# Idle products on PE ahead of three waits, and ScalarE's transfers issued at other places, in a one-core decoder kernel

## The chip, the cores and the metric

The kernel runs on one core of a Trainium2 chip. The number that counts is the device time of one execution in microseconds. Before the change three runs gave 1988.98, 1989.26 and 1990.42 us; the median is 1989.26 us.

## The reference

One inference step of a small decoder trunk, for a prompt of 256 tokens and for 8 samples of 8 tokens each, 320 tokens in all, everything in 32-bit floats. Layer 0 is gated linear attention (GLA) followed by a mixture of experts; a projection then makes keys, values and forget gates from the residual stream; layer 1 is attention with a forget gate over these and over 1024 cached positions per sample, again followed by a mixture of experts.

```python
# each layer: modulate, mixer, residual + norm, modulate, experts, residual + norm
u = x * (1 + sc_a) + sh_a
out, s_T = _gla_mixer(u, s0, ...)            # layer 0; layer 1: _fox_mixer(u, ctx, ...)
x = _layer_norm(ALPHA * x + (1 + g_a) * out, ln_g[l, 0], ln_b[l, 0])
u = x * (1 + sc_m) + sh_m
y = _moe(u, ...)                             # 64 experts, 8 per token, and a shared one
x = _layer_norm(ALPHA * x + (1 + g_m) * y, ln_g[l, 1], ln_b[l, 1])
# routing: the 4 best of 8 groups by the sum of their two best scores, then the 8 best experts
s = sigmoid(xf @ w_router); sb = s + router_bias
w = s[chosen] / sum(s[chosen]) * 2.5
y = sum over chosen experts of w * (silu(x @ w_gate[e]) * (x @ w_up[e])) @ w_down[e]
# GLA, per chunk: S <- S * exp(b_last) + k^T v, for the prompt from zero, for each sample from state_gla
```

## The kernel before

Each engine has a program of its own in written order; semaphores tie them together. SyncE issues the large weight transfers, GpSimd the gathers and scatters of token rows and the stores of the modulation vectors, ScalarE all smaller transfers: modulation vectors, norm weights, GLA states, router weights, outputs. An engine that issues a transfer goes on when its queue has taken it; if the queue doesn't take it, everything behind it on that engine waits.

**Weights.** `ring` in SBUF holds 9 units of 1 MB. In the expert stages three slots of three units hold one expert each: gate and up weights (2 MB) and down weights (1 MB). SyncE loads expert e+3 into a slot as soon as PE has finished with expert e there.

**GLA stage (layer 0).** The loop at L1163 on ScalarE, with its counterparts at L1639 (VectorE) and L2281 (PE), goes over three token tiles t = 0, 1 (prompt) and 2 (all samples). ScalarE takes the exponentials (L1167 to L1171), copies a gate projection out of PSUM (`w_in_out`, L1121), copies the transposed queries (L1179, L1188), and later takes squares and a root for the RMS norm (L1208, L1211). PE computes the attention product L2309 only after the copy L1188. Between these steps PE works off the products of the modulation vectors (`ada`, L2204), each on 2 MB of weights. The eight sample states, 512 KB each, are used in tile 2 only. At t = 0 ScalarE issues five of them (L1174, `load_state` at L1159), directly ahead of its copies for that tile; the other three follow at t = 1 behind the store of the prompt's state (L1202). A state goes as 128 partitions by 4 heads of 1 KB.

**Front of the experts (`moe_front`).** PE multiplies by the router weights and runs one `ada`. VectorE chooses the experts (`choose`, L1714 to L1745). PE waits for that at L2399, turns the choice round (L2401), counts (L2405), ranks (L2407, L2410), and waits at L2412 for VectorE, which sorts 320 tokens per expert into lists of up to 64 (`list_rows`, L1750 and L1751, eight rounds). PE turns the lists (L2415), VectorE makes row numbers of them, GpSimd gathers the rows of the first three experts (L887), and PE waits at L2500 for the numbers and in `rows` for the first gather.

**Experts.** For each expert PE multiplies by gate and up (`gate_up`, L2456), turns the next expert's gathered rows (L2448), waits for ScalarE's Silu (L1282) and VectorE's product (L1872), turns the hidden values (L2463) and multiplies by the down weights (L2468). ScalarE copies the result out (L1276) one expert later. A step `i` is three experts; steps `SHARED_FROM` = 7 to 15 have a part of the shared expert ahead of them, and the work of these steps is written out rather than looped.

**ScalarE's transfers in the expert stage.** In layer 0, ahead of step 7, ScalarE loads the modulation of the key/value projection (`load_modulation(2, 1, "kv")`, L1299: four transfers, 1.6 MB in all) and the last columns of its weights (L1300), which go in 1024 pieces of 32 bytes. In step 7 it stores the weights of the sample tokens (L1306, 2 KB), in step 8 it waits for that store and reads them back rearranged (L1309, L1310). `load_gate` (L1313) brings a gate vector and two norm vectors, four transfers and 1.8 MB, ahead of step 16. VectorE needs the rearranged weights at expert 43, and the modulation and norm vectors at experts 50 and 51 (`fold_norm`, L1911).

## Time and profile before

| | |
|---|---|
| profiled execution, time | 1986.65 us |
| its span | 1985.1 us |
| median of the three timed runs | 1989.26 us |
| PE busy | 1612.7 us, 81% |
| PE weight loads | 987.1 us, 50% |
| VectorE, ScalarE, GpSimd busy | 628.3, 278.6, 334.1 us |
| data moved | 674.03 MB, mean 340 GB/s |
| mean granted PE clock | 0.934 of full |
| experts of layer 0 and 1, first hidden transpose to that of expert 59 | 514.9 and 495.1 us |

The profile cuts the span in pieces and gives for each the busy time of every engine, the clock that PE was granted (1.00 is 2.4 GHz, 0.50 is 1.2 GHz), the busy share of the 16 DMA engines, and the rate. A timeline row is a start, a duration, the engine, the line, the operation and the number of instructions that were merged in it; in square brackets stands how long the engine had been idle, and what ended it.
### The profile page before, as it was taken

How to read it: one execution, taken by the hardware profiler on the slowest of the kernel's cores; microseconds unless marked ns; L12 is line 12 of the kernel's file. 1: busy time of each engine (PE TensorE's matmuls, PEld its weight loads, DVE VectorE, ACT ScalarE, POOL GpSimd, SP SyncE). 2: the span in 40 equal slices, each digit the busy share in tenths (PEclk: the TensorE clock that was granted, in tenths of full speed). 3: DMA queues.
4: the chain of work that ended last, by engine and by line, in shares of the span. 5: the costliest groups of instructions: out<-in, count | busy, mean ns of one | idle time of the engine just before them, and what ended most of it. 6: DMA issues, size and time to landing. Idle time of an engine off the chain costs nothing. (4 is left out here: it accounts for less than half of the span.)

```text
span 1985.1 us, 32240 instructions
## 1 busy us (share of the span) xinstructions
PE 1612.7 (81%) x12465; PEld 987.1 (50%) x12466; DVE 628.3 (32%) x1718; ACT 278.6 (14%) x609; POOL 334.1 (17%) x411
## 2 busy tenths in 40 slices
PE   6997989587768998777799877786887899887775
PEld 4455655354434555443466655544544555544442
DVE  1112246511403332221421244447213233321225
ACT  0221221011001111010012122211010111110110
POOL 3000100122212222221000100000222222222220
PEclk8998999799989999998889898887999999999997
DMA  9479874699998999997844399995899999999965
GB/s 348 185 266 358 311 290 159 264 424 423 424 353 318 394 422 421 412 422 317 367 146 177 106 376 369 372 362 201 341 424 423 409 420 405 422 419 407 410 273 242
DMA packets 113861, 674.03 MB, mean 340 GB/s; under 512 B 26679, under 2 KB 39095, under 8 KB 73300
## 3 DMA queue, kind: packets, MB, share of 16 engines
q1 hardware_dynamic: 66736, 571.24, 71.5%
q10 hardware_dynamic: 21236, 54.92, 7.7%
q0 software_dynamic: 25776, 46.27, 6.4%
q8 instruction: 82, 1.34, 0.3%
q14 instruction: 31, 0.25, 0.0%
HBM read 651.03 MB, written 46.94 MB: 352 GB/s over the span
## 5 line engine op out<-in xcount | busy, mean ns | idle before, releaser
L2456 PE MATMUL bank<-ring,work 128*64 128x256 f32 x4128 | 483.4, 387 | 94.2 <-DMA ring<-in_exp_w 91.1
L2456 PEld LDWEIGHTS bank<-ring,work 128*64 128x64 f32 x4128 | 328.2, 139 | 285.6 <-issue 101.2
L2468 PE MATMUL bank<-ring,work 128*64 128x512 f32 x1032 | 254.6, 611 | 63.7 <-DVE work L1874 60.4
L887 POOL DMA_INDIRECT work<-u_d,work x128 | 130.9, 1023 | 784.0 <-DVE work L1842 460.4
L1842 DVE COPY work<-work 128x1 int32<-128x1 int32 (+1 forms) x128 | 19.3, 153 | 661.9 <-ACT work L1282 661.1
L2182 PE MATMUL bank<-ring,uT 128*128 128x512 f32 (+1 forms) x768 | 219.3, 500 | 3.2 <-DMA ring<-in_fox_w_o 2.3
L2182 PEld LDWEIGHTS bank<-ring,uT 128*128 128x128 f32 (+1 forms) x768 | 104.8, 168 | 112.0 <-issue 98.7
L894 POOL DMA_INDIRECT pair_d<-work x128 | 132.4, 1035 | 116.0 <-issue 68.6
L2468 PEld LDWEIGHTS bank<-ring,work 128*64 128x64 f32 x1032 | 74.5, 138 | 153.1 <-issue 148.8
L1276 ACT COPY work<-bank 128x512 f32<-128x512 f32 x128 | 75.0, 586 | 399.7 <-PE bank L2468 370.9
L2448 PE MATMUL bank<-ident,work 128*128 128x128 f32 x516 | 97.5, 312 | 11.9 <-DMA work<-u_d,work 11.9
L1282 ACT ACTIVATE work<-bank 128x128 f32<-128x128 f32 x128 | 35.5, 277 | 506.5 <-PE bank L2456 506.5
L2448 PEld LDWEIGHTS bank<-ident,work 128*128 128x128 f32 x516 | 72.5, 209 | 62.3 <-issue 62.3
L1839 DVE COPY work<-bank 128x512 f32<-128x512 f32 x128 | 87.1, 681 | 1.3 <-PE bank L2448 1.3
L2463 PE MATMUL bank<-ident,work 128*128 128x128 f32 x129 | 42.7, 331 | 41.4 <-DVE work L1872 32.4
L2600 PE MATMUL bank<-uT,ring 128*128 128x320 f32 x256 | 73.0, 448 | 0.0
L2204 PE MATMUL bank<-ring,cT 128*32 128x128 f32 x1792 | 63.8, 304 | 9.4 <-DMA ring<-in_ada_w 8.4
L2204 PEld LDWEIGHTS bank<-ring,cT 128*32 128x32 f32 x1792 | 55.4, 123 | 17.9 <-DMA ring<-in_ada_w 10.0
L2600 PEld LDWEIGHTS bank<-uT,ring 128*128 128x128 f32 x256 | 50.4, 198 | 22.2 <-issue 3.2
L1874 DVE COPY work<-bank 128x128 f32<-128x128 f32 x128 | 37.3, 291 | 54.3 <-PE bank L2463 54.3
L869 POOL DMA_DIRECT2D mod_d<-ada_out x24 | 17.2, 716 | 210.1 <-DVEq L1512 205.4
L2463 PEld LDWEIGHTS bank<-ident,work 128*128 128x128 f32 x129 | 18.0, 139 | 66.7 <-DVE work L1872 65.5
(372 smaller groups left out, 1515.1 us busy)
## 6 DMA issues: line engine op xcount, KB each, us to landing
ring<-in_exp_w SPq DMA_DIRECT2D x128, 2048.0 KB, 21.1
ring<-in_exp_w SPq DMA_DIRECT2D x128, 1024.0 KB, 20.4
ring<-in_ada_w SPq DMA_DIRECT2D x24, 2048.0 KB, 11.7
ring<-in_cache_k SPq DMA_DIRECT2D x64, 512.0 KB, 14.5
ring<-in_cache_v SPq DMA_DIRECT2D x64, 512.0 KB, 15.9
ring<-in_gla_w_in SPq DMA_DIRECT2D x6, 2048.0 KB, 17.3
ring<-pair_d ACTq DMA_DIRECT2D x6, 2048.0 KB, 21.9
ring<-in_kv_w_mod SPq DMA_DIRECT2D x4, 2048.0 KB, 10.6
```

Of the source, the lines that this page charges most:

```text
L887: pool.indirect_dma_start(out=xg[:, s, :], out_offset=None, in_=u_d, in_offset=bass.IndirectOffsetOnAxis(ap=xi[:, s:s + 1], axis=0), bound ...
L894: pool.indirect_dma_start(out=pair_d, out_offset=bass.IndirectOffsetOnAxis(ap=yi[:, s:s + 1], axis=0), in_=y_sb[:, s, :], in_offset=None, ...
L1276: act.copy(y_sb[:, s, :], psum[3 + s][:, :]).then_inc(sem("y_ready"), 1)
L1839: dve.tensor_copy(xT[:, s, :], psum[3 + s][:, :]).then_inc(sem("xT_ready"), 1)
L1874: dve.tensor_copy(hT[:, s, :], psum[s][:, 2 * P:3 * P]).then_inc(sem("hT_ready"), 1)
L2182: ins = mm(out, uT[:, c, t0:t0 + r], ring_pair(unit)[:, c, cols], start=(c == 0), stop=(c == KT - 1), skip_group_check=(t == ST))
L2204: ins = mm(psum[ada_banks(n).bank(n)][32 * i:32 * i + 32, 0:P], cT[:, c, :], ring_pair(unit)[:, c, i * P:(i + 1) * P], start=(c == 0), sto ...
L2448: ins = pe.transpose(psum[3 + s][:, j * P:(j + 1) * P], xg[:, s, j:512:4], ident[:, :])
L2456: ins = mm(psum[s][64 * c:64 * c + 64, 0:2 * P].rearrange("p (a n) -> p a n", a=2), xT[:, s, j * P + 64 * half:j * P + 64 * half + 64], gu ...
L2463: pe.transpose(psum[s][:, 2 * P:3 * P], hs[:, s, :], ident[:, :]).then_inc(event, 1)
L2468: ins = mm(psum[3 + s][64 * c:64 * c + 64, :], hT[:, s, 64 * f:64 * f + 64], w[:, f, c * 512:(c + 1) * 512], start=(f == 0), stop=(f == 1) ...
L2600: ins = mm(psum[lin.bank(job)][:, 0:TOK], ring_pair(unit)[:, c, i * P:(i + 1) * P], uT[:, c, :], start=(c == 0), stop=(c == KT - 1))
```

## The change

A function `idle_products(n)` is added. It multiplies the 128x128 identity by itself n times into a PSUM bank that is overwritten later; no other engine reads the result or waits for it. PE runs 8 of these ahead of the wait for the choice, 26 ahead of the wait for the lists, and 22 ahead of the wait for the row numbers, in both layers. The transfers of ScalarE are issued at other places: of the five states of tile 0 two go at the end of tile 0 and three behind the query copies of tile 1; the key/value modulation goes in step 7, one vector behind each of its experts, behind the store of the sample weights; the wait for that store and the read back go from step 8 to step 11; the four transfers of `load_gate` go in step 16, ahead of its first, second and third expert. VectorE's `fold_norm` goes from experts 50 and 51 to 53 and 54.

```diff
@@ ScalarE, GLA tiles @@
                 if t == 0:
                     wait(act, "la_ready", 3)
-                    for b in range(5):
-                        load_state(b)
                 w_in_out(GLA_FIRST, t)
...
                 act.copy(diag, src).then_inc(signal("qdT_ready"), 1)
+                if t == 1:
+                    for b in range(2, 5):
+                        load_state(b)
...
                 if t < ST:
                     w_in_out(GLA_FIRST + 1, t)
+                if t == 0:
+                    for b in range(2):
+                        load_state(b)
@@ ScalarE, experts @@
-                if l == 0:
-                    wait(act, "weighed", 1)
-                    load_modulation(2, 1, "kv")
-                    act.dma_start(w_small[:, :, 0:FH], W["kv_w_rest"][0]...).then_inc(sem("router_loaded"), 16)
+                def load_next(s):
+                    if s == 0:
+                        load_mod(2, mscale, "scale_kv", 1, sem("mod_loaded"))
+                    elif s == 1:
+                        load_mod(2, mshift, "shift_kv", 1, sem("mod_loaded"))
+                    else:
+                        act.dma_start(w_small[:, :, 0:FH], W["kv_w_rest"][0]...).then_inc(sem("router_loaded"), 16)
                 for i in range(SHARED_FROM, SHARED_TO):
                     shared_part(l, *shared_step(i))
                     if i == SHARED_FROM:
...
-                    elif i == SHARED_FROM + 1:
+                    elif i == SHARED_FROM + 4:
                         act.wait_ge(sem("w8_stored"), 16 * (l + 1))
                         act.dma_start(w8_halves[:, :], w8_d).then_inc(sem("w8_halved"), 16)
                     for s in range(3):
                         one(i * 3 + s, s, 0)
-                load_gate(2 * l + 1)
-                with act.Fori(SHARED_TO, 20) as i:
+                        if i == SHARED_FROM and l == 0:
+                            load_next(s)
+                for s in range(3):
+                    if s == 0:
+                        load_mod(2 * l + 1, mgate, "gate_m", l, sem("gate_loaded"))
+                    else:
+                        w = (W["ln_g"], W["ln_b"])[s - 1]
+                        act.dma_start(ln[:, s - 1, :], row(w[l, 1], D)).then_inc(sem("gate_loaded"), 16)
+                    one(SHARED_TO * 3 + s, s, 0)
+                with act.Fori(SHARED_TO + 1, 20) as i:
@@ VectorE, experts @@
-                    elif e in (50, 51) and l == 0:
-                        fold_norm(1, 2, e - 50)
+                    elif e in (53, 54) and l == 0:
+                        fold_norm(1, 2, e - 53)
@@ PE @@
+            def idle_products(n):
+                for _ in range(n):
+                    mm(psum[1][:, 0:P], ident[:, :], ident[:, :], start=True, stop=True)
...
                 ada(FRONT_ADA[l])
+                idle_products(8)
                 wait(pe, "chosen", l + 1)
...
+                idle_products(26)
                 wait(pe, "tab2_ready", l + 1)
...
+                late.wait_freed(pe, FRONT_ADA[l])
+                idle_products(22)
                 wait(pe, "index_ready", l + 1)
-                late.wait_freed(pe, FRONT_ADA[l])
                 rows(0, 0, 0, fresh=True)
```

On PE, in the front of layer 0, the program before has the `ada` products (first row), the steps on the choice, and the first expert's rows and weights:

```order
L2204 MATMUL bank<-ring,cT 32x128 x32
L2401 MATMUL bank<-ident,work 64x128 x2
L2401 MATMUL bank<-ident,work 64x64
L2405 MATMUL bank<-work,ones 128x64 x3
L2407 MATMUL bank<-mscale,before 64x320
L2410 MATMUL bank<-before,mscale 128x64 x2
L2410 MATMUL bank<-before,mscale 64x64
L2415 MATMUL bank<-ident,mshift 128x64
L2448 MATMUL bank<-ident,work 128x128 x4
```

In the changed program the same place reads as follows; the lines have other numbers, and L2398 is the added product.

```order
L2220 MATMUL bank<-ring,cT 32x128 x32
L2398 MATMUL bank<-ident 128x128 x8
L2423 MATMUL bank<-ident,work 64x128 x2
L2423 MATMUL bank<-ident,work 64x64
L2427 MATMUL bank<-work,ones 128x64 x3
L2429 MATMUL bank<-mscale,before 64x320
L2432 MATMUL bank<-before,mscale 128x64 x2
L2432 MATMUL bank<-before,mscale 64x64
L2398 MATMUL bank<-ident 128x128 x26
L2438 MATMUL bank<-ident,mshift 128x64
L2398 MATMUL bank<-ident 128x128 x22
L2471 MATMUL bank<-ident,work 128x128 x4
```

Three groups of products were added; nothing else on PE moved.

On ScalarE, at the first GLA tile, the program before issues five states between the exponentials and the copies:

```order
L1170 ACTIVATE mscale<-bank 128x4x2
L1160 DMA work<-in_state_gla 128x4x256 x2
L1160 DMA mgate<-in_state_gla 128x4x256
L1160 DMA ln<-in_state_gla 128x4x256 x2
L1121 COPY work<-bank 128x512
L1179 COPY mshift<-bank 128x512
L1188 COPY work<-bank 128x8x64
```

In the changed program the second tile, from its query copies on, reads:

```order
L1177 COPY mshift<-bank 128x512
L1186 COPY work<-bank 128x8x64
L1160 DMA mgate<-in_state_gla 128x4x256
L1160 DMA ln<-in_state_gla 128x4x256 x2
L1203 DMA out_gla_prompt<-mscale 128x4x256
L1160 DMA work<-in_state_gla 128x4x256 x3
L1209 ACTIVATE mshift,stat<-bank 128x256 x4
```

The first tile has no transfer left ahead of its copies, and seven now follow each other in the second tile.

On ScalarE, at step 7 of layer 0, the program before has the modulation ahead of the Silu of the shared expert (L1257) and the store (L1306):

```order
L1049 DMA mscale<-mod_d 128x1024
L1050 DMA mscale<-mod_d 64x1x1024
L1049 DMA mshift<-mod_d 128x1024
L1050 DMA mshift<-mod_d 64x1x1024
L1300 DMA w_small<-in_kv_w_rest 128x8x8
L1257 ACTIVATE work<-bank 128x256
L1306 DMA w_d<-w 64x8
L1276 COPY work<-bank 128x512
```

In the changed program (L1261 is the Silu, L1314 the store, L1280 and L1286 an expert's copy and Silu):

```order
L1261 ACTIVATE work<-bank 128x256
L1314 DMA w_d<-w 64x8
L1280 COPY work<-bank 128x512
L1286 ACTIVATE work<-bank 128x128
L1049 DMA mscale<-mod_d 128x1024
L1050 DMA mscale<-mod_d 64x1x1024
L1280 COPY work<-bank 128x512
L1286 ACTIVATE work<-bank 128x128
L1049 DMA mshift<-mod_d 128x1024
L1050 DMA mshift<-mod_d 64x1x1024
```

The store is now the first transfer of the stage on this queue, and at most two follow each other.

## Rows read from the trace of the kernel before

**Rows 1.** Windows: start:end, us, busy of PE, PEld, DVE, ACT, POOL, clock, DMA share, GB/s
```profile
539.93:895.39 355.46, 287.79 (x1918) 169.62 (x1918) 100.05 (x316) 38.57 (x91) 80.52 (x78) 0.95 0.96 392
1561.82:1896.53 334.71, 284.58 (x1917) 168.65 (x1917) 93.07 (x310) 38.76 (x91) 80.37 (x78) 0.99 1.00 412
380.52:539.93 159.41, 130.60 (x901) 75.71 (x901) 39.55 (x137) 17.24 (x40) 39.84 (x39) 1.00 1.01 419
```

**Rows 2.** Timeline, ScalarE and its queue: start, duration, work, [idle before <-releaser]
```profile
155.61 0.60 ACTq L1160 DMA_DIRECT2D mgate<-in_state_gla  x1
156.23 16.97 ACTq L1160 DMA_DIRECT2D ln<-in_state_gla  x2
173.25 0.58 ACT L1121 COPY work<-bank 128x512 f32<-128x512 f32 x1 [17.05 <-issue]
```

**Rows 3.** Timeline, PE, around the first three instructions after the wait
```profile
174.99 2.08 PE L2309 MATMUL bank<-mshift,mgate 128*128 128x128 f32 x8 [9.97 <-ACT work L1188]
177.00 3.64 PE L2204 MATMUL bank<-ring,cT 128*32 128x128 f32 x64
...
213.52 1.16 PE L2309 MATMUL bank<-mshift,mgate 128*128 128x128 f32 x8
214.61 1.95 PE L2204 MATMUL bank<-ring,cT 128*32 128x128 f32 x64
```

**Rows 4.** Windows: the stretch before the later loads
```profile
200.00:215.00 15.00, 15.00 (x168) 9.48 (x163) 3.54 (x7) 4.50 (x8) 1.37 (x2) 1.00 0.50 167
```

**Rows 5.** Timeline, ScalarE queue, first GLA tiles, the last three states
```profile
230.97 7.67 ACTq L1160 DMA_DIRECT2D work<-in_state_gla  x3
```

**Rows 6.** Timeline, ScalarE and its queue, layer 0, from expert 20
```profile
549.82 10.53 ACTq L1306 DMA_DIRECT2D w_d<-w  x1
599.32 0.58 ACT L1276 COPY work<-bank 128x512 f32<-128x512 f32 x1 [18.18 <-DMA w_d<-w]
```

**Rows 7.** Timeline, PE, same stretch
```profile
561.65 0.47 PE L2463 MATMUL bank<-ident,work 128*128 128x128 f32 x1 [7.59 <-DVE work L1872]
600.53 0.47 PE L2463 MATMUL bank<-ident,work 128*128 128x128 f32 x1 [15.51 <-DVE work L1872]
```

**Rows 8.** Windows: the second wait
```profile
590.00:600.00 10.00, 0.00 (x0) 0.00 (x0) 0.00 (x0) 0.68 (x2) 0.00 (x0) 0.50 0.45 192
```

**Rows 9.** DMA issues: store of the weights, layer 0 and 1, KB, us to landing
```profile
w_d<-w ACTq DMA_DIRECT2D x1, 2.0 KB, 49.1
...
w_d<-w ACTq DMA_DIRECT2D x1, 2.0 KB, 6.8
```

**Rows 10.** Timeline, PE, front of layer 0, and first expert of layer 1
```profile
344.31 3.64 PE L2204 MATMUL bank<-ring,cT 128*32 128x128 f32 x64
351.37 0.80 PE L2401 MATMUL bank<-ident,work 128*64 128x128 f32 x3 [3.41 <-DVE work L1745]
365.23 0.36 PE L2415 MATMUL bank<-ident,mshift 64*128 64x64 f32 x1 [8.71 <-DVE mshift L1755]
371.51 1.10 PE L2448 MATMUL bank<-ident,work 128*128 128x128 f32 x4 [5.92 <-DMA work<-u_d,work]
373.47 6.29 PE L2456 MATMUL bank<-ring,work 128*64 128x256 f32 x32 [0.86 <-DVE work L1839]
390.01 3.65 PE L2456 MATMUL bank<-ring,work 128*64 128x256 f32 x32
...
1394.80 5.92 PE L2456 MATMUL bank<-ring,work 128*64 128x256 f32 x32 [0.86 <-DVE work L1839]
```

**Rows 11.** Windows: clock in the front of layer 0
```profile
348.00:350.00 2.00, 0.00 (x0) 0.00 (x0) 1.83 (x7) 0.00 (x0) 0.00 (x0) 0.98 0.63 131
352.00:378.00 26.00, 10.52 (x42) 6.45 (x43) 18.60 (x41) 1.70 (x2) 3.95 (x4) 0.50 0.58 222
378.00:380.00 2.00, 2.00 (x15) 1.08 (x13) 0.00 (x0) 0.19 (x1) 0.00 (x0) 0.80 0.00 0
```

**Rows 12.** Timeline, PE, layer 0, expert 49
```profile
804.13 6.00 PE L2456 MATMUL bank<-ring,work 128*64 128x256 f32 x32 [5.48 <-DMA ring<-in_exp_w]
```

4 lines of the change are left out of this document (2 added, 2 removed).

## The prediction

> **What bounds the kernel now.** I read the windows by stage first, to see which resource is full where. Between the hidden transposes of expert 0 and expert 20 of layer 0 the DMA engines are full, 1.01 at 419 GB/s, and PE is busy for 131 of 159 us: the experts are bound by their weights [rows 1]. The same holds for experts 20 to 59 of layer 1: share 1.00, 412 GB/s, 334.7 us. Layer 0 needs 355.5 us for the same 39 experts at a share of 0.96, with slightly more bytes. So 20.8 us separate two stages that run the same program, and the DMA engines rest in the slower one. Elsewhere PE bounds or, in the fronts, a chain of waits.
>
> The timelines of ScalarE and PE then say why. In the first GLA tile the third state is taken by the queue in 0.60 us, but the last two hold ScalarE for 16.97 us [rows 2]. The copy behind them comes late, PE stands 9.97 us for it, and its next two groups run at half clock [rows 3]. In the experts of layer 0 the issue of a 2 KB store takes 10.53 us, and later ScalarE waits 18.18 us for that store to land [rows 6]; PE stands 7.59 and 15.51 us behind these [rows 7], and in one stretch of 10 us the DMA engines are only 45% busy, as no slot is freed [rows 8]. Last, in the fronts, PE waits 3.41, 8.71 and 5.92 us and then does its first expert in 6.29 us instead of 3.65 [rows 10].
>
> **Part 1, the states.** With no transfer ahead of the copies of tile 0, the copy L1188 follows its input at once, and the 9.97 us go. So does the cold clock behind them: L2309 takes 1.16 instead of 2.08 us and the `ada` 1.95 instead of 3.64 [rows 3], together 2.61. That is 12.6 us, and PE is the engine that everything waits for here. What is late next is a weight load: 1.5 MB of states now fall into tile 1. The window before has the DMA engines half idle for 15 us [rows 4], which is 15 x 0.50 x 0.42 MB/us = 3.2 MB of room, so I take back only 1 us. The two states at the end of tile 0 cost ScalarE two short issues (0.60 each, [rows 2]) where it waits for PE anyway. The danger is the queue: at tile 1 three states are followed, some 18 us later, by a store and three more, and these already hold ScalarE for 7.67 us before [rows 5]. That wait is hidden now, almost to the microsecond, behind PE's products. If the queue isn't empty by then, it grows: by nothing, or by as much again, 7.7 us. I take nothing, as the DMA engines have the room. Part 1: -11.6, between -4 and -12.6.
>
> **Part 2, the transfers among the experts.** The store now enters an empty queue. Layer 1 shows that case: the store lands after 6.8 us there, against 49.1 us in layer 0 [rows 9], and its wait is now four steps, not one, behind it. Both stalls of ScalarE go. The modulation follows in pairs, one expert apart, where the third of a row of issues cost 0.60 us [rows 2]; the 1024 small pieces come last, and the next transfer on the queue is some ten experts later. The gain isn't the 23 us that PE stood, since the stage is bound by DMA. Layer 0 moves 355.46 us x 392 GB/s = 139.3 MB; at the 412 GB/s of layer 1 this is 338.2 us, 17.3 less. Lower bound: only the hole of [rows 8] and one like it behind it is closed, 2 x 0.5 x 10 = 10 us. Upper bound: the 419 GB/s of the first experts [rows 1], 332.5 us, 23 less. I take 17.3, as layer 1 is the same program without the two stalls.
>
> Spreading the gate vector and the norms cures one stop: expert 49 waits 5.48 us for weights and then runs at 6.00 instead of 3.65 us [rows 12, 10]. But the 1.8 MB have to be moved in any case, 4.3 us at 420 GB/s, and the queue of weights stays full meanwhile. I count 0, with 2 us per layer as the other end. VectorE's `fold_norm` at experts 53 and 54 waits for them, three experts behind their last issue; behind it there are `hT` copies that PE needs, so a late landing would cost, but three experts are 3 x 334.7 / 39 = 25.7 us.
>
> The Trainium skill ("Trainium Kernel Development and Optimization", Key Constraints) says that transfers issued by SP, ACT and POOL run on the same 16 DMA engines, and that spreading them over issuing engines saves only issue time. By that rule moving transfers about gains nothing in a stage whose DMA engines are full; it is rival 3 below. The trace agrees for most of the stage but not for the hole of [rows 8]. Another page, "DMA: Bandwidth & Descriptors", Queues, rings and completion order, says that each DMA engine changes between its queues packet by packet; by that rule 1024 pieces of 32 bytes each wait for a large weight packet, which fits 49.1 us for the 2 KB behind them [rows 9], and would leave the sum as it is.
>
> **Part 3, the idle products.** One is two matrix records of 128x128 by 128, the form of L2309, where eight records (four products) take 2.08 us at half clock and 1.16 us at full [rows 3]: 0.52 and 0.29 with the tail, and, as the end of a run hides its latency, some 0.47 and 0.26 in a long run. So 8 cost 2.1 to 3.8 us against a wait of 3.41, 26 cost 6.8 to 12.2 against 8.71, and 22 cost 5.7 to 10.3 against 5.92. At full clock all three fit; at half clock none does, and PE would be late by 0.4, 3.5 and 4.4 us, 8.3 per layer. The clock decides, and it is half from 352 to 378 us [rows 11].
>
> The first 8 start at 347.95, when the clock has just risen to full (0.98 from 348 to 350, [rows 11]), behind 3.64 us of `ada` at half clock [rows 10]. It fell while PE stood for 3.41 us. The 26 start either at full clock or at half; in the second case they lift it in the same way after about 4 us, and are done in 4 + 17.5 x 0.26 = 8.5 us: in time. Then PE stands for 2 to 4 us again, and the 22 probably start at half clock. Expert 0 shows a slower rise: from 373.47 to about 378.8 (0.80 over 378 to 380), 5.3 us [rows 10, 11]. With 3.7 to 5.3 us to the rise the 22 take 7.3 to 8.1 us, 1.4 to 2.2 later than the first gather; if the clock held, 5.7 and no delay. What comes back: the first expert in 3.65 instead of 6.29 us (5.92 in layer 1), which is 2.64 and 2.27; of the 1.10 us of its row transposes I estimate 0.4 off, by the halves of L2309; and I estimate 0.7 in the steps on the choice if they run at full clock, as VectorE waits for PE no longer than that there: 3.6 per layer. Less 1.4: 2.2 per layer, 4.4 for both. It counts in full although the weights bound the stage, since no transfer runs from 378 to 380 (DMA 0.00, [rows 11]): the slots are full and the next load waits for the end of that expert. Bounds per layer: +3.6 with no delay; -8.3 with the clock half throughout.
>
> **The sum.** 11.6 + 17.3 + 4.4 = 33.3 us off the profiled 1986.65: 1953.3. The median of the timed runs lies 2.6 above the profiled time, so I predict 1956 us.
>
> **The rivals.**
> 1. *The queue of the states isn't empty at tile 1.* Speaks for it: seven transfers now follow each other there, and 7.67 us are lost on four [rows 5]. Against: 18 us lie between, with half idle DMA engines ahead. Price 7.7: about 1964 us.
> 2. *The products never lift the clock, or only at their end.* For it: 26 us at 0.50 in which PE did small work [rows 11]. Against: `ada` and the first expert did lift it. Then 2 x 8.3 = 16.6 are lost and 4.4 not gained: 1977 us.
> 3. *Bytes are bytes:* the stage is bound by DMA, and the stalls in layer 0 only used slack. For it: a share of 0.96 already. Then of part 2 only the difference of 0.96 to 1.00 less the extra 1.4 MB at the lower bound comes, 10 us: 1963 us.
> 4. *Slower than before: every lone issue now waits as the long ones did.* Place: ScalarE between a Silu and the copy of the last expert's result. The change has 13 issues there (5 in step 7 of layer 0, 4 in step 16 of each layer). If each took the 8.5 us of a blocked state (16.97 / 2, [rows 2]) and PE stood for the part above the 3 us that ScalarE has to spare, 13 x 5.5 = 72 us would be lost, and 33 - 72 = 39 us slower: 2028. It decides against the change from 5.6 us per issue. Against it: the third issue in a row took 0.60.
>
> **How the numbers follow.** Forecast 60%: 1956, by itself 1950 to 1962. Rival 1: 14%; rival 3: 10%; rival 2: 11%; rival 4: 2%; the rest, 3%, is small mishaps that eat most of the gain. The range holds the forecast, rivals 1 and 3 and the upper bound of part 2: 1946 to 1968. A measurement of this kernel tells 0.2%, 4 us, from no change. All but rival 4 and half of the rest lie far below 1985: faster 96%, same 1.5%, slower 2.5%.
>
> **What would show it.** Part 1: L2309 behind tile 0 starts within 1 us of the `ada` before it, at full clock; ScalarE's issues at tile 1 hold it no longer than 8 us. Part 2: experts 20 to 59 of layer 0 take 336 to 342 us, the store lands within 10 us, no stop of ScalarE above 5 us behind its queue. Part 3: the first expert takes about 3.7 us in both layers, and the first row transposes begin 1 to 2 us after the gather has landed. The forecast is wrong if experts 20 to 59 of layer 0 still take over 346 us, if PE stands over 4 us anywhere between 160 and 260 us, or if the clock is half at the first expert.

## The result and the profile after

Four runs of the changed kernel gave 1967.49, 1968.41, 1972.60 and 1975.73 us, median 1970.5; the kernel before beside them 1989.1. The ratio is 0.9913, with a 95% interval of 0.9893 to 0.9934: the change takes 0.9% off, clear of the noise but less than 2%. The prediction was 1956, with a range up to 1968: the sign was right, the size was not, and the time lies outside the range. The profiled execution took 1967.49 us, 14.2 more than the 1953.3 that the sum gave.

I cut both traces at the same instructions of PE and compare stretch by stretch (us):

| stretch | before | changed | difference | forecast |
|---|---|---|---|---|
| start to the first attention product (L2309/L2325), tile 0 | 165.02 | 164.33 | -0.7 | 0 |
| from there to that of tile 1 | 48.50 | 39.80 | -8.7 | part 1: -12.6 |
| from there to the norm behind tile 2 | 76.70 | 80.85 | +4.2 | part 1: +1 |
| to the last transposes ahead of `moe_front` | 50.59 | 50.18 | -0.4 | 0 |
| to the hidden transpose of expert 0, layer 0 | 39.71 | 35.82 | -3.9 | part 3: -2.2 |
| experts 0 to 20 | 159.41 | 159.73 | +0.3 | 0 |
| experts 20 to 59 | 355.46 | 348.05 | -7.4 | part 2: -17.3 |
| to the last transposes in layer 1 | 467.33 | 465.35 | -2.0 | 0 |
| to expert 0, layer 1 | 38.76 | 37.76 | -1.0 | part 3: -2.2 |
| experts 0 to 20, and 20 to 59 | 495.05 | 495.61 | +0.6 | 0 |

Up to the last transposes 5.65 us came of the 11.6 of part 1, so 6.0 are missing; part 2 is short by 9.9; the rest is 1.7 better. 6.0 + 9.9 - 1.7 is the 14.2.

**GLA tiles.** PE's timeline of the changed kernel (start, duration, line, [idle before <-releaser]) where rows of before stand in [rows 3], and last the `ada` of tile 1 in the kernel before that answers to the third row:

```profile
164.33 1.16 PE L2325 MATMUL bank<-mshift,mgate 128*128 128x128 f32 x8
167.79 3.56 PE L2220 MATMUL bank<-ring,cT 128*32 128x128 f32 x64 [2.30 <-DMA ring<-in_ada_w]
...
216.10 3.40 PE L2220 MATMUL bank<-ring,cT 128*32 128x128 f32 x64 [3.35 <-DMA ring<-in_ada_w]
...
222.96 1.95 PE L2204 MATMUL bank<-ring,cT 128*32 128x128 f32 x64 [0.82 <-DMA ring<-in_ada_w]
```

The 9.97 us of waiting are gone, and the attention product runs at full clock. But the next `ada` waits 2.30 us for its own weights, which the long wait had covered, and runs at half clock. In tile 1 a wait for weights grows from 0.82 to 3.35 us, and the `ada` behind it needs 3.40 us instead of 1.95. ScalarE's queue is quiet, as forecast:

```profile
189.93 1.43 ACTq L1160 DMA_DIRECT2D work<-in_state_gla  x2
202.59 0.37 ACTq L1160 DMA_DIRECT2D mgate<-in_state_gla  x1
203.00 1.08 ACTq L1160 DMA_DIRECT2D ln<-in_state_gla  x2
225.59 7.72 ACTq L1160 DMA_DIRECT2D work<-in_state_gla  x3
```

The last row is the 7.67 of [rows 5], unchanged.

**Experts.** The windows of experts 20 to 59, layer 0 and layer 1 (columns as in [rows 1]), and then PE at expert 24 of layer 0:

```profile
530.71:878.76 348.05, 289.25 (x1918) 171.37 (x1918) 100.07 (x316) 38.83 (x91) 80.52 (x78) 0.98 0.99 403
1542.02:1877.48 335.46, 286.46 (x1918) 170.18 (x1918) 93.11 (x310) 38.83 (x91) 80.35 (x78) 0.99 1.00 411
...
561.48 0.44 PE L2458 MATMUL bank<-ident,work 128*128 128x128 f32 x2
565.91 6.02 PE L2479 MATMUL bank<-ring,work 128*64 128x256 f32 x32 [3.99 <-DMA ring<-in_exp_w]
```

The waits of 7.59 and 15.51 us [rows 7] are gone, and so is the hole in the DMA share: it is 0.99. Yet the rate is 403 GB/s, not the 412 that I had carried over from layer 1. No issue holds ScalarE for more than 0.7 us in this stage: the store is taken at once and lands after 7 us (two stores, one per layer).

```profile
540.59 0.50 ACTq L1314 DMA_DIRECT2D w_d<-w  x1
544.26 0.37 ACTq L1049 DMA_DIRECT2D mscale<-mod_d  x1
544.67 0.65 ACTq L1050 DMA_DIRECT2D mscale<-mod_d  x1
...
DMA to landing us min/median/max: 6.9/7.0/7.1
```

**Fronts.** PE from the last transposes to the first rows in layer 0, and the end of the same chain in layer 1, with two windows of its clock (the third number from the right):

```profile
339.68 2.05 PE L2398 MATMUL bank<-ident 128*128 128x128 f32 x16
344.93 0.58 PE L2423 MATMUL bank<-ident,work 128*64 128x128 f32 x3 [3.20 <-DVE work L1761]
349.80 8.85 PE L2398 MATMUL bank<-ident 128*128 128x128 f32 x52
358.58 0.27 PE L2438 MATMUL bank<-ident,mshift 64*128 64x64 f32 x1
358.78 5.18 PE L2398 MATMUL bank<-ident 128*128 128x128 f32 x44
364.97 0.72 PE L2471 MATMUL bank<-ident,work 128*128 128x128 f32 x4 [1.01 <-DMA work<-u_d,work]
366.55 3.67 PE L2479 MATMUL bank<-ring,work 128*64 128x256 f32 x32 [0.86 <-DVE work L1855]
...
346.00:354.00 8.00, 8.00 (x32) 6.56 (x32) 7.11 (x17) 1.27 (x1) 0.00 (x0) 0.50 0.97 407
356.00:366.00 10.00, 8.68 (x73) 8.13 (x71) 8.66 (x20) 0.00 (x0) 3.94 (x4) 1.00 0.12 34
...
1374.17 0.72 PE L2471 MATMUL bank<-ident,work 128*128 128x128 f32 x4 [0.92 <-DMA work<-u_d,work]
1375.74 5.36 PE L2479 MATMUL bank<-ring,work 128*64 128x256 f32 x32 [0.86 <-DVE work L1855]
```

This is one trace; the fronts of others went another way, see the account of part 3 below. Here, in layer 0, the 8 products end 3.20 us early and the clock falls behind that stop, as it did before the change; the 26 start at half clock, it rises while they run, and they end just as the lists are ready. The 22 run at full clock throughout, are not late, and the first expert takes 3.67 instead of 6.29 us. In layer 1 the products do their work too, but the clock falls once more just as the first expert begins: 5.36 us.

### The profile page after: what moved, and what is told of

Read it like the earlier page. It is cut to its first block and busy times, and to the rows that moved or that the text cites. A ratio compares the mean times of both kernels' runs of the same rounds, so it can differ in the third digit from the quotient of the medians.

```text
span 1965.7 us, 32677 instructions
## 1 busy us (share of the span) xinstructions
PE 1637.0 (83%) x12689; PEld 1016.6 (52%) x12690; DVE 628.3 (32%) x1718; ACT 279.1 (14%) x609; POOL 334.1 (17%) x411
## 5 line engine op out<-in xcount | busy, mean ns | idle before, releaser
L1280 ACT COPY work<-bank 128x512 f32<-128x512 f32 x128 | 75.1, 587 | 368.3 <-PE bank L2491 367.7
L1286 ACT ACTIVATE work<-bank 128x128 f32<-128x128 f32 x128 | 35.6, 278 | 527.7 <-PE bank L2479 527.7
L2471 PEld LDWEIGHTS bank<-ident,work 128*128 128x128 f32 x516 | 72.1, 209 | 52.3 <-issue 52.3
L2220 PE MATMUL bank<-ring,cT 128*32 128x128 f32 x1792 | 62.0, 298 | 13.7 <-DMA ring<-in_ada_w 12.6
L2486 PE MATMUL bank<-ident,work 128*128 128x128 f32 x129 | 42.4, 329 | 18.6 <-DVE work L1888 9.7
L1525 DVE TENSOR_TENSOR ada_out<-bank,ada_bias 128x128 f32<-128x128 f32 x28 | 8.2, 292 | 136.2 <-PE bank L2220 130.1
## 6 DMA issues: line engine op xcount, KB each, us to landing
ring<-in_ada_w SPq DMA_DIRECT2D x24, 2048.0 KB, 11.2
```

The lines of the kernel that those rows point to most:

```text
L1280: act.copy(y_sb[:, s, :], psum[3 + s][:, :]).then_inc(sem("y_ready"), 1)
L2220: ins = mm(psum[ada_banks(n).bank(n)][32 * i:32 * i + 32, 0:P], cT[:, c, :], ring_pair(unit)[:, c, i * P:(i + 1) * P], start=(c == 0), sto ...
L2471: ins = pe.transpose(psum[3 + s][:, j * P:(j + 1) * P], xg[:, s, j:512:4], ident[:, :])
L2486: pe.transpose(psum[s][:, 2 * P:3 * P], hs[:, s, :], ident[:, :]).then_inc(event, 1)
```

## Experiments

All edits start from the changed kernel unless it is said otherwise. The number that decides is most often the length of a stretch in the profiled execution, because single runs scatter. Over all twenty traces experts 0 to 20 of layer 0 lie within 0.9 us and experts 20 to 59 of layer 1 within 2.6, while whole runs of one kernel lie up to 19 us apart.

### Each part by itself

These four take the diff shown ahead of the prediction apart: before with the products only (`d1_products`), with the states' new places only (`d2_states`), with the new places among the experts only (`d3_experts`), and the changed kernel without `idle_products` (`d4_no_products`).

> The kernel before with the 8, 26 and 22 products alone, all transfers where they were. Theory A (the parts are separate, each worth what the two traces show at its place: 3.9 us in the front of layer 0 and 1.0 in that of layer 1): 4.9 us less than before, about 1984. Theory B (the products are what makes the changed kernel scatter by 8 us from run to run, since they let the clock fall or not): a scatter of over 5 us between runs here too, and none in a kernel without them. My prediction had 4.4 less.

> The kernel before with the states of GLA alone issued at the other places. Theory A: 5.7 us less than before (what the front transposes of layer 0 show between the two traces), about 1983.5; the wait of 9.97 us is gone, and two new ones of 2.3 and 3.4 us for modulation weights stand in tile 0 and 1. The prediction had 11.6 less, 1977.5. Rival: the gain at the front is lost again by GLA's later states, under 3 us less.

> The kernel before with the transfers among the experts alone at the other places, fold_norm at experts 53 and 54 with them. Theory A: experts 20 to 59 of layer 0 take 7.4 us less, 348.0, and those of layer 1 0.8 more; about 1982.5. The prediction had 17.3 less, 1972. Rival (the products and states disturb this stage in the changed kernel, through the clock or the phase of the slots): experts 20 to 59 of layer 0 here take 338 to 342 us.

> The changed kernel without any of its 8, 26 and 22 products. Theory A: slower than the changed kernel by 4.9 us, about 1975. Theory B: its runs lie within 2 us of each other, where those of the changed kernel lie within 8. Rival: within 2 us of the changed kernel's median, as the weights bound the experts anyway and what the first expert wins is lost again behind it.

| kernel | median, us | ratio to before, 95% | tile 0 to 1 | tile 1 to norm | front L0 | experts 20-59 L0 | front L1 |
|---|---|---|---|---|---|---|---|
| products only | 1981.3 | 0.9965 [0.9951, 0.9978] | 46.6 | 78.1 | 35.6 | 357.3 | 37.8 |
| states only | 1985.8 | 0.9986 [0.9969, 1.0003] | 39.0 | 81.6 | 39.1 | 357.3 | 38.6 |
| experts only | 1980.6 | 0.9956 [0.9942, 0.9970] | 48.3 | 77.2 | 39.2 | 348.2 | 38.7 |
| without products | 1976.4 | 0.9941 [0.9924, 0.9959] | 38.7 | 82.6 | 39.8 | 347.4 | 38.8 |

(Front: from the last transposes to the hidden transpose of expert 0.) Each part moves its own stretch, and every other one lies within 2.5 us of the kernel before, so the parts are separate as theory A has it; the three gains of the ratios, 0.35, 0.14 and 0.44%, add up to 0.93%, as the whole change has 0.87%. Taken singly, the sizes in whole runs agree less well. The products gave 7.7 us where theory A had 4.9. The states alone gave 3.2 us where it had 5.7, and their interval includes 1: up to the last transposes ahead of `moe_front` the trace has 6.0 us less than before, but at its end no gain is left (1986.70 us against 1986.65). It went in later stretches that differ by as much between any two traces, so the whole runs can't show what the states are worth. The rival for the experts falls: alone, too, the transfers bring 7 us and not 17. Theory B on the scatter falls as well: with the products alone the runs lie 7.2 us apart, but with the states alone 12.3. `d4_no_products` stayed within 1.7 us, but that was four runs; where the scatter is from stays open, though part of it lies ahead of all edits (the first attention product comes between 162.1 and 169.6 us in the twenty traces, its own wait left out).

### What takes part 1's gain back

```diff
                 if t == 0:
                     wait(act, "la_ready", 3)
+                if t == 1:
+                    for b in range(2, 5):
+                        load_state(b)
                 w_in_out(GLA_FIRST, t)
...
                 act.copy(diag, src).then_inc(signal("qdT_ready"), 1)
-                if t == 1:
-                    for b in range(2, 5):
-                        load_state(b)
```

> The changed kernel with the three states of tile 1 issued 6.6 us earlier, behind the exponentials, into a stretch where the DMA engines run empty (28% busy from 200 to 205 us), rather than behind the copy of the queries. Theory A (the wait of 3.4 to 4.2 us for modulation weights in tile 1, and the half clock behind it, come from these states being moved at the same time as those weights): that wait falls under 1 us and the ada behind it takes 1.95 us; from the attention product of tile 1 to the norm behind tile 2 77 us instead of 81 to 82; 4 to 5 us less, 1966. Rival B (the weights are late by themselves, since PE now comes 9.5 us earlier): the wait stays at 3 to 4 us, and the stretch at 81.

The windows of the changed kernel (200 to 210 us), then those of this one with its PE row:

```profile
200.00:205.00 5.00, 5.00 (x83) 3.87 (x82) 0.98 (x2) 1.66 (x3) 0.09 (x1) 1.00 0.28 80
205.00:210.00 5.00, 5.00 (x80) 4.36 (x79) 0.98 (x2) 0.00 (x0) 1.28 (x2) 1.00 1.11 391
```

```profile
198.00:203.00 5.00, 5.00 (x81) 3.63 (x80) 0.98 (x2) 1.66 (x3) 0.00 (x0) 1.00 1.03 338
...
211.96 1.96 PE L2220 MATMUL bank<-ring,cT 128*32 128x128 f32 x64 [0.83 <-DMA ring<-in_ada_w]
```

In the changed kernel the DMA engines are nearly empty until 204 us, as no slot is free for weights; then the weights of two `ada` and three states are issued within 5 us of each other. Issued 8 us earlier, counted from the attention product of tile 1, the states fill the empty stretch, the wait shrinks from 3.35 to 0.83 us, as long as before the change, the `ada` behind it runs at full clock, and tile 1 to the norm takes 78.2 us instead of 80.9. That is theory A. The edit was part of four more kernels below: 78.0, 78.3, 77.0 and, in the last, 82.0. The wait was 0.53 to 0.82 us in the first three and 1.74 in the last, against 3.34 to 4.16 in the twelve traces that have the new places without this edit. In the last, `c4_states_kv_last`, the clock fell behind that wait and again behind one of 1.06 us for ScalarE, so that the product there took 6.57 us instead of 3.67. Its third state was not taken at once (rows of ScalarE's queue):

```profile
196.50 1.14 ACTq L1160 DMA_DIRECT2D ln<-in_state_gla  x1
...
197.68 5.10 ACTq L1160 DMA_DIRECT2D ln<-in_state_gla  x1
```

But it wasn't in `s2_states_early` (3.65 us) and `c2_states_products` (3.09 us) either, which kept the gain; what set the last kernel apart stays open. The median of `s2_states_early` was 1964.5, ratio 0.9889 [0.9858, 0.9919]. The 2.0 us wait for weights in tile 0 stayed.

### What the key/value transfers cost among the experts

First the 1024 pieces of 32 bytes, then the modulation left out. (PE reads the columns in their new order; that line of the edit isn't shown.)

```diff
-                        act.dma_start(w_small[:, :, 0:FH], W["kv_w_rest"][0].rearrange("p (c n) -> p c n", c=KT))
+                        flat = w_small.rearrange("p c n -> p (c n)")
+                        act.dma_start(flat[:, 0:KT * FH], W["kv_w_rest"][0])
```

> The changed kernel, with the last columns of the key/value weights (32 KB) loaded in 128 pieces of 256 bytes instead of 1024 pieces of 32 bytes; the values and products are the same. Theory A (the 1024 pieces take turns with the weights' packets and hold them up from expert 25 to 30): experts 20 to 59 of layer 0 take 3 to 4 us less than the changed kernel's 348.1, so 344 to 345, and experts 24 to 30 take 54 to 55 us instead of 57.6. Rival B (tiny pieces cost nothing that shows): 347.5 to 348.5, and experts 24 to 30 stay at 57 to 58.

Measured: 349.0 us for experts 20 to 59 and 57.6 for 24 to 30. The tiny pieces cost this stage nothing that shows: rival B. They only take longer themselves, 46.6 us to land against 20.8 in 128 pieces. The Trainium skill ("DMA: Bandwidth & Descriptors", Why small descriptors are slow) says that every packet and every descriptor carries a fixed overhead. The runs don't contradict that; for 32 KB it is too little to be seen in the length of the stage.

```diff
-                    if s == 0:
-                        load_mod(2, mscale, "scale_kv", 1, sem("mod_loaded"))
+                    if s == 0:
+                        one_column(mscale, "scale_kv", sem("mod_loaded"))
...
+                    act.copy(dst[:, 0, :].rearrange("p (a b) -> p a b", a=8), ones[:, :].unsqueeze(1).to_broadcast([P, 8, P]))
```

> As the run before, and the four transfers of the key/value modulation (1.57 MB) are left out: ScalarE fills their buffers with ones instead (so the modulation of that stage is left out of the result). Theory A (all that layer 0's experts take above layer 1's, 12.6 us, comes from these transfers: 3.8 for the bytes, the rest from how they hold up the queue of weights): experts 20 to 59 take 335.5 to 337 us, and experts 20 to 24 take 35.5 instead of 42.0. Rival B (the bytes count, no more: 1.57 MB by 0.412 MB per us): 3.8 us less than the run before. Rival C (something else in layer 0 is slower, as the shape of the experts' lists): over 340 us.

This kernel has the 128 pieces of the last one. Without the four transfers: 339.0 us, and 35.6 for experts 20 to 24, exactly layer 1's. The queues' shares show how (packets, MB, share of the 16 engines), first from 551 to 561 us in the changed kernel, then in this one:

```profile
q1 hardware_dynamic: 241, 2.45, 65.3%
q10 hardware_dynamic: 206, 0.73, 20.9%
q0 software_dynamic: 218, 0.38, 13.1%
```

```profile
q1 hardware_dynamic: 351, 3.64, 87.4%
q0 software_dynamic: 260, 0.50, 13.0%
```

In both the engines are full (the shares add up to 99 and 100%). But with three queues they move 3.56 MB in 10 us, with two 4.14. The weights get 3.75 MB per 100% of share instead of 4.16, and ScalarE's queue gets 3.5. So a byte of modulation costs more than a byte, and the bytes beside it become dearer. The whole run took 2088.8 us: the missing modulation spoils layer 1's routing (behind its expert 59 the trace has 219 us instead of 88), and only layer 0 is read here, and in the run after it.

Over all traces with the transfers in place experts 20 to 59 of layer 0 took 348.0 us (nine, 347.2 to 349.0), and over the seven without them there 339.8 (339.0 to 341.3): 8.2 us for 1.57 MB, whose bytes alone are 3.8 us at 412 GB/s.

```diff
-    act.dma_start(dst[:, 0, :], dram(mod_d, at, [[0, P], [1, D]]))
+    act.dma_start(dst[:, 0, :], W["x_prompt"].rearrange("b t d -> (b t) d")[0:P, :])
```

(The load for the 64 sample tokens is changed in the same way; the semaphores are left out here.)

> The changed kernel, with the key/value modulation's four transfers reading 128 and 64 different rows of the prompt instead of the same row again and again (same bytes, same pieces of 4 KB, same places; the modulation is left out of the result by that). Without these transfers experts 20 to 59 of layer 0 took 339.0 us, with them 348 to 349. Theory A (the 10 us are the bytes, 3.8, and the loss from three queues taking turns, whatever they read): 347 to 349.5 again. Rival B (reading one row 128 times is slow in itself): 342 to 344, the bytes alone.

346.1 us, 1.1 below the lowest of the nine and 2.0 below their mean, between the two theories. By this one trace, reading one row 128 times costs about 2 us of the 8.2; 3.8 are bytes; some 2.4 are left for the three queues sharing the engines, of which no run shows the price apart.

```diff
-                        if i == SHARED_FROM and l == 0:
-                            load_next(s)
+                        if i == SHARED_FROM and l == 0 and s == 0:
+                            for n in range(3):
+                                load_next(n)
...
+                load_gate(2 * l + 1)
+                with act.Fori(SHARED_TO, 20) as i:
```

> The changed kernel, but the transfers among the experts go in a row again: the key/value modulation and the weights' last columns all behind expert 21 (behind the store, as in the changed kernel), the gate and norm vectors all four ahead of expert 48. Theory A (what counts is that the store goes first, and the bytes; the spread itself is worth nothing): experts 20 to 59 of layer 0 take 347 to 350 us, as in the changed kernel (348.1), those of layer 1 334 to 336.5. Rival B (the spread saves, as ScalarE is held by a row of issues): over 352 in layer 0. Rival C (the spread costs, since each lone transfer makes a stop of its own): 345 or less in layer 0, and experts 45 to 59 take 124 us instead of 126.7.

Burst or spread, the experts take the same: 347.8 and 334.7 us, median 1970.6. All five issues of the key/value burst were taken in 0.37 to 0.65 us each. So were the five in the kernel before, 0.34 to 0.63 us; what was held for the 10.53 us of [rows 6] was the store, the sixth. With the store ahead of the burst the stage is as short as with the transfers spread: its place is what counts. Whether it was the sixth place or the pieces ahead of it that held the store there, no run shows, as none puts it behind the modulation without them.

### Can the transfers go elsewhere?

```diff
-                        if i == SHARED_FROM and l == 0:
-                            load_next(s)
...
                 for e in range(60, 64):
                     one(e, e % 3, 0)
+                    if l == 0 and e < NE - 1:
+                        load_next(e - 60)
@@ VectorE @@
-                    elif e in (53, 54) and l == 0:
-                        fold_norm(1, 2, e - 53)
...
                 rows_returned(NE - 1, 0)
+                if l == 0:
+                    fold_norm(1, 2, 0)
+                    fold_norm(1, 2, 1)
```

> The changed kernel, with the key/value modulation and the last columns loaded behind experts 60, 61 and 62 instead of 21, 22 and 23, and fold_norm behind expert 63 instead of at 53 and 54. There the DMA engines are 22 to 61% busy for 10 us. Theory A (the transfers cost 10 us where the DMA engines are full, and little where they are not): experts 20 to 59 take 338 to 340 us; the stretch from expert 59 to the last front transposes of layer 1 grows by 0 to 3 us from 465.4; in all 6 to 10 us less than the changed kernel, 1961 to 1965. Rival B (the six vector operations of fold_norm, some 6 us, fall on the path between the experts and the projection): no gain.

The first half of theory A came, the second didn't: 339.9 us for experts 20 to 59, but 476.5 from expert 59 to layer 1 (changed kernel: 465.4), 1977.9 in all. PE's waits from 870 to 960 us (us in total, times, longest) have a new one, for `fold_norm`:

```profile
PE bank L2480 <- DVE work L1944: 9.1, 1, 9.1
```

The next kernel puts `fold_norm` behind the overflow experts; the one after it loads behind expert 63 as well:

```diff
@@ VectorE, k2_fold_late and k3_kv_last @@
             for n in OVER_ADA:
                 add_ada(n)
+            fold_norm(1, 2, 0)
+            fold_norm(1, 2, 1)
             combine(0, 2)
@@ ScalarE, k3_kv_last @@
                 y_out(NE - 1, 0, stored_before(NE - 1, 0, 0))
+                if l == 0:
+                    for n in range(3):
+                        load_next(n)
```

> As the run that loads the key/value modulation behind experts 60 to 62, but fold_norm stands behind the overflow experts and the last ada, where VectorE waits some 9 us for gathered pairs, and no longer directly behind expert 63. That run won 8.8 us among experts 20 to 59 and lost 11 behind them, and PE waited 9.1 us for VectorE there. Theory A (fold_norm on the path to the overflow experts was the whole loss): the stretch from expert 59 to the last front transposes of layer 1 falls from 476.5 to 466 to 469; 6 to 9 us less than the changed kernel. Theory B (half of the loss is fold_norm, half the transfers, as the DMA engines are still full until expert 61): 470 to 473; 2 to 5 us less.

> As the run before, with the transfers behind expert 63, ahead of the overflow experts, where the DMA engines were 15% busy for 5 us in the changed kernel. Theory A (fold_norm was the whole loss): as the run before, 466 to 469. Theory B (the transfers held up experts 60 to 62): 466 to 468 here against 470 to 473 there. Rival C (they now land too late for fold_norm, and the stores of the first normed tiles wait): 472 or more.

With `fold_norm` late, 473.4 (changed kernel: 465.4); with the transfers behind expert 63 as well, 476.3, in two later kernels 470.4 and 475.6. In `k2_fold_late` experts 59 to 63 took 41.3 us instead of 34.5: the transfers hold up these experts as they had held up those from 21 on. In `k3_kv_last` these took 34.6, but now the `ada` weights behind the overflow expert are late. PE in the changed kernel, and then in `k3_kv_last`:

```profile
934.94 1.96 PE L2220 MATMUL bank<-ring,cT 128*32 128x128 f32 x64 [1.79 <-DMA ring<-in_ada_w]
945.54 1.19 PE L2578 MATMUL bank<-work,uT 128*128 128x256 f32 x2 [8.64 <-DMA work<-pair_d]
```

```profile
931.65 3.64 PE L2221 MATMUL bank<-ring,cT 128*32 128x128 f32 x64 [11.21 <-DMA ring<-in_ada_w]
940.39 1.19 PE L2579 MATMUL bank<-work,uT 128*128 128x256 f32 x2 [5.10 <-DMA work<-pair_d]
...
908.59 0.33 SPq L663 DMA_DIRECT2D ring<-in_ada_w  x1
908.65 0.34 ACTq L1049 DMA_DIRECT2D mscale<-mod_d  x1
```

The wait for weights grows by 9.4 us, the one behind it shrinks by 3.5. The last two rows say why: both are issued at the end of expert 63, in the same 0.1 us, SyncE because a slot came free, ScalarE by its place. The second weight load, 1.05 us behind the first and in the midst of the modulation's, lands 22.0 us after its issue, in the changed kernel 13.3. It is the collision of part 1 over again. Of the 8.2 us won 4 to 11 are lost: the cost is moved, not removed. `fold_norm` had a share of the loss in `k1_kv_end`, where PE waited the 9.1 us for it; how much of it came through to the end can't be read from single traces, as 476.5 against 473.4 is less than one placing scatters by (470.4 to 476.3).

### More products

```diff
-                idle_products(8)
+                idle_products((19, 17)[l])
...
-                idle_products(26)
+                idle_products(36)
...
-                idle_products(22)
+                idle_products(25)
```

> The changed kernel with more idle products, so that PE hardly stands in either front: 19 (layer 0) and 17 (layer 1) instead of 8, 36 instead of 26, 25 instead of 22. Theory A (the clock falls where PE stands for 2.5 to 3.2 us behind the 8, and again around the gather's 0.9 us in layer 1): the clock stays full through the choice, the first expert takes 3.65 us in both layers. From the last transposes ahead of the front to the hidden transpose of expert 0: 34 us in layer 0 instead of 35.8, 34.5 in layer 1 instead of 37.8; 4 to 5 us less in all, 1966. Rival B (the clock falls anyway where PE's work changes to small transposes with waits of 0.9 us, and the added products make PE late): no gain, or 1 to 3 us per layer slower than the changed kernel.

No gain, as rival B has it, though not where it has it: the clock held through the waits of 0.9 us and fell behind a longer one. PE with 36 and 25 products in layer 0, and the clock behind the stop:

```profile
358.65 0.27 PE L2438 MATMUL bank<-ident,mshift 64*128 64x64 f32 x1 [1.75 <-DVE mshift L1771]
358.86 7.47 PE L2398 MATMUL bank<-ident 128*128 128x128 f32 x50
...
360.00:362.00 2.00, 2.00 (x11) 2.00 (x11) 1.85 (x5) 0.00 (x0) 0.56 (x1) 0.50 0.00 0
```

The choice ran at full clock, as wanted, and the lists came 0.6 us earlier. But then 36 products at full clock were done 1.75 us too soon, the clock fell behind that, and the 25 took 7.47 us and made PE late. The front took 36.3 and 37.1 us. With 43 in the middle (`c1_all`, below) it took 36.4 and 35.3, with 40 (`c2_states_products`) 35.7 and 38.0. In this last the 40 took 10.8 us in both layers, and in layer 1 the clock was half in the steps on the choice as well. A fixed number of products fits one clock history and not the others.

### Combinations

These join the edits above; their expectations name which.

> Three edits of the changed kernel together: the states of tile 1 behind the exponentials (measured 3.0 us less in the stretch from tile 1 to the norm, 6 in the median), the key/value modulation behind experts 60 to 62 (as the run before), and 19/17, 43 and 22 idle products. The last: with 36 in the middle PE still stood for 1.75 us, the clock fell behind it and the 25 took 7.5 us instead of 5.9; 7 more fill that. Theory A: clock full through both fronts up to the first expert; from the last transposes to expert 0 35.1 us in layer 0 and 35.5 in layer 1 (36.3 and 37.1 with 19/17, 36, 25; 35.8 and 37.8 in the changed kernel); in all 12 to 16 us less than the changed kernel, 1955 to 1959. Rival B: the clock falls somewhere anyway and the products make PE late; 36 to 38 us in both fronts, and 1960 or more in all.

1969.9 us, in place of the 1955 to 1959 of theory A (with the placing of `k1_kv_end`, whose loss at the end it keeps: 478.0 us). The fronts went as A says in layer 1 only.

> The changed kernel with the states of tile 1 behind the exponentials, and 14 (layer 0) and 13 (layer 1), 40 and 22 idle products. Theory A: 3 to 4 us less by the states, 1.5 by the products (35.3 us from the last transposes to expert 0 in both layers, where the changed kernel has 35.8 and 37.8): 1965 to 1966. Rival (the products only trade standing for lateness, and 6 us of scatter between runs hide the rest): 1967 to 1970.

> The kernel before this one, with the key/value modulation behind expert 63 and fold_norm behind the overflow experts as well. Theory A (in the experts of layer 0 the transfers cost 8.8 us, and behind them 2 at most): 1957 to 1960, faster than the changed kernel by 10 to 13. Theory B: the end of the stage takes half of it back, 1961 to 1964. Rival C: all of it, 1966 or more.

> The changed kernel as it is, beside the next one on the same chip, since single runs scatter by 4 us either way and the kernels to be told apart by 3 to 6. 1969 to 1972 us; experts 20 to 59 of layer 0 take 347 to 349 us again.

> The changed kernel with its 8, 26 and 22 products, the states of tile 1 behind the exponentials, the key/value modulation behind expert 63 and fold_norm behind the overflow experts. Theory A (the transfers' cost among the experts, 8.3 us, is won, 5 to 6 of it are lost at the end of the stage, and the earlier states win 3): 5 to 6 us less than the changed kernel beside it, 1964 to 1966. Rival (the end of the stage takes all back, and the states' gain is lost in later waits): within 2 us of it.

| kernel | median, us | ratio to before, 95% |
|---|---|---|
| changed | 1970.5 | 0.9913 [0.9893, 0.9934] |
| changed, again | 1970.0 | 0.9907 [0.9886, 0.9928] |
| `k3_kv_last` (two runs) | 1964.9 | 0.9882 [0.9850, 0.9914] |
| `c2_states_products` | 1968.6 | 0.9903 [0.9882, 0.9924] |
| `c3_with_kv_last` | 1965.7 | 0.9891 [0.9870, 0.9913] |
| `c4_states_kv_last` | 1970.3 | 0.9898 [0.9864, 0.9932] |

`c2_states_products` came out as its rival has it, and `c3_with_kv_last` between theory B and rival C. None is told apart from the changed kernel: all intervals overlap. The last pair, six runs each on one chip, ends even, and `c4_states_kv_last` scatters from 1958.4 to 1977.8. The expectation of 5 to 6 us less missed. What is still open there is the scatter; I have no version that beats the changed kernel for certain.

## Why the prediction was right or wrong

**Part 1: the mechanism was right, the term "I take back only 1 us" was not.** The wait of 9.97 us and the half clock of the attention product went, 10.9 us, as worked out. Two things took their place. The `ada` of tile 0 now waits 2.3 us and runs at half clock, because its weights land when they land: the sum took that row at 1.95 us from tile 1, where weights were early. And three states collide with weights in tile 1: 2.5 us more of waiting than before and 1.45 of clock, where 1 us was allowed. The reason given, "the DMA engines half idle for 15 us" [rows 4], was true of the window and wrong as an argument. That room is idle since SyncE has no free slot to load into, and it ends when the states begin. Before, over the traces with the old places, tile 0 to tile 1 took 47.8 us on average and tile 1 to the norm 77.3 (three); with the new places 39.7 and 81.7 (twelve). So the part is worth 3.6 us there, just below its lower bound of 4. Rival 1 didn't come: the three last states were issued in 7.72 us.

**Part 2: the removal was right, the term of 17.3 was oversized by 9.9.** Both stalls went, the store landed in 7 us, and layer 0's hole is closed. The step that failed is "at the 412 GB/s of layer 1". The stage moved 348.05 us x 403 = 140.3 MB; the 1.0 MB more than in the sum are 2.4 us, and the rate is 7.6. I took the difference of the layers to be the stalls. It also held transfers that layer 1 doesn't have, which cost 8.2 us spread or in a row. The step rests on layer 1 being "the same program", and that was not so. Rival 3, "bytes are bytes", names the right place but is still too mild: even its 10 us, my lower bound, is more than the 7.4. The Trainium skill ("Trainium Kernel Development and Optimization", Key Constraints) says that transfers issued by several engines run on the same 16 DMA engines and interleave, which saves only issue time. The queues' shares agree: with three queues or two the engines are full, and what changes is what a full share moves.

Another look at the stalls shows the same. The gain came between experts 20 and 24: 60.6 us before, 42.0 now. Then the kernel before catches up, since the slots were full behind its stalls: 54.4 us against 57.6 from 24 to 30, 116.0 against 121.8 from 30 to 45, 124.5 against 126.7 from 45 to 59. Of 18.6 won 11.2 are given back. Some 4.4 us by which layer 0 is above layer 1 even without the four transfers (339.8 against 335.4) stay unexplained.

**The gate spread** was counted as 0, and it is: 347.8 and 334.7 us as a burst.

**Part 3: the total was about right, the steps behind it were not.** Without products the fronts took 39.5 and 38.7 us (four traces each), with 8, 26 and 22 of them 35.9 and 36.5 (twelve each). That is 3.6 and 2.2 us, 5.8 against a forecast of 4.4; the medians with and without them differ by 7.7 and 5.9. The price of a product was right: 5.18 us for 22 is 0.235 each, estimated at 0.26. The step on the 22 was right in half of the fronts only. I had the 26 end early, the clock fall behind that, and the 22 start at half and end 1.4 us late. In the trace shown above the 26 end in time or 1.05 us early, the 22 start at full clock and end early. But in eleven of the 24 fronts with 8, 26 and 22 products, both of the changed kernel's second trace among them, it went as I had it (layer 0 of `a2_changed_again`):

```profile
358.66 0.27 PE L2438 MATMUL bank<-ident,mshift 64*128 64x64 f32 x1 [2.35 <-DVE mshift L1771]
358.86 6.81 PE L2398 MATMUL bank<-ident 128*128 128x128 f32 x44
```

There the 22 took 6.7 to 6.8 us instead of 7.3 to 8.1, and the row transposes began 0.6 to 0.8 us after the first gather had landed: right in kind, with half the delay. The clock of the first expert was no sure gain either. In layer 0 it was full in all twelve traces. In layer 1 seven have it full, with 35.4 to 35.6 us for the front, and five have it fall, with 37.8 to 38.0; all five are fronts in which the 22 had run at full clock. The 0.7 us in the choice came in neither layer of the profiled run, since the clock was half there; in layer 0 of `a2_changed_again` it was full.

**Of the signs named ahead,** those of part 1 held (full clock, start within 1 us, 7.72 us of issue). For part 2 the store's landing held, and the 336 to 342 us failed. In part 3 the first expert held in one layer. The sign on the row transposes failed, as PE waited 1.01 us for the gather instead of being late. Of the three that were to say that the forecast is wrong, two came: experts 20 to 59 of layer 0 took over 346 us, and the clock was half at the first expert of layer 1.

## What to carry to other kernels

A share of idle DMA time read in a window isn't room for a transfer: ask when the next large load will be issued, and put the others well ahead of it, since what is issued beside it makes it late (PE waited 3.35 us instead of 0.82 in one place here, 11.2 instead of 1.8 in another). When two stages of the same program differ, list the transfers that only one has, and price them by what they do to a full stretch (here 8.2 us for 1.57 MB) before the rest of the difference is put down to a stall. And a stall of an engine ahead of full buffers is partly caught up later, so its length isn't its price.

## What the runs showed of the hardware that I had not expected

- With the engines 99% busy, three queues moved 3.56 MB in 10 us where two moved 4.14. Part of it is reading one row 128 times, about 2 us of 8.2 by one trace.
- 1024 pieces of 32 bytes cost a full stage no more than 128 of 256 bytes (348.0 and 349.0 us), with nothing behind them in their queue, although they took 46.6 us to land instead of 20.8.
- TensorE's clock fell from 2.4 to 1.2 GHz behind stops of 3.20, 2.51, 2.35 and 1.75 us, and in five of twelve traces around two stops of 0.9 to 1.0 and 0.86 us with small work between them. Such stops left it full in other traces. One of about 1.4 us did both: behind 1.39 us and the small products after it the clock fell in layer 0 of `a2_changed_again`, behind 1.46 us it stayed full in layer 0 of `k2_fold_late`.
- Runs of one kernel lay up to 19 us apart; the first 165 us, ahead of every edit, contribute up to 7.5 of that.
